# The expert number for the down products is read right behind the next block's up products

**Profile.** The page is one execution under the profiler, slowest core; times in us unless marked ns, Lnnn a source line. Parts: engine busy times, 40 slices in busy tenths (PEclk is TensorE's granted clock), DMA queues, the critical chain, the costliest instruction groups (busy, mean ns, idle before and its releaser), DMA issues. The chain is left out here.

```text
span 3592.9 us, 43145 instructions
## 1 busy us (share of the span) xinstructions
PE 3255.4 (91%) x15900; PEld 2526.3 (70%) x15901; DVE 1397.0 (39%) x1944; ACT 1087.2 (30%) x1743; POOL 625.9 (17%) x488
## 2 busy tenths in 40 slices
PE   5899999999699999998999998999898599999970
PEld 4677888888589999987888887877787344444430
DVE  6544385486434444433233232344322411111117
ACT  4455211111133333323444443337332011111113
POOL 3110111111322221211101100044321110010004
PEclk8999999999899999998999999999999699999995
DMA  2212211221223333214122211543332456896439
GB/s 112 91 54 70 71 59 59 75 71 49 86 87 81 88 95 80 81 53 179 62 80 74 80 59 72 195 146 119 113 123 94 187 195 243 315 347 235 160 122 374
DMA packets 164060, 443.15 MB, mean 123 GB/s; under 512 B 13360, under 2 KB 70720, under 8 KB 147936
## 3 DMA queue, kind: packets, MB, share of 16 engines
q1 hardware_dynamic: 137760, 345.90, 28.5%
q0 software_dynamic: 16928, 61.52, 4.6%
q10 hardware_dynamic: 9216, 33.56, 2.3%
HBM read 310.12 MB, written 130.81 MB: 123 GB/s over the span
## 5 line engine op out<-in xcount | busy, mean ns | idle before, releaser
L145 PE MATMUL front_pp<-h_hi,front_w_hi 128*128 128x512 f32 (+1 forms) x1152 | 455.9, 396 | 24.9 <-POOL h_lo L483 24.9
L146 PE MATMUL front_pp<-h_lo,front_w_hi 128*128 128x512 f32 (+1 forms) x1152 | 451.6, 392 | 0.0
L147 PE MATMUL front_pp<-h_hi,front_w_lo 128*128 128x512 f32 (+1 forms) x1152 | 451.4, 392 | 0.0
L2159 PE MATMUL moe_pu<-moe_wa,moe_xT 128*128 x832 | 368.6, 596 | 4.6 <-issue 2.9
L583 DVE SCALAR_TENSOR_TENSOR front_work<-front_work,front_taps 128x2048 f32<-128x2048 f32 x120 | 312.5, 2604 | 4.3
L2159 PEld LDWEIGHTS moe_pu<-moe_wa,moe_xT 128*128 128x128 f32 x832 | 158.9, 191 | 205.2 <-issue 205.2
L145 PEld LDWEIGHTS front_pp<-h_hi,front_w_hi 128*128 128x128 f32 (+1 forms) x1152 | 217.2, 189 | 74.7 <-POOL h_lo L483 19.3
L146 PEld LDWEIGHTS front_pp<-h_lo,front_w_hi 128*128 128x128 f32 (+1 forms) x1152 | 217.4, 189 | 48.3 <-issue 1.9
L147 PEld LDWEIGHTS front_pp<-h_hi,front_w_lo 128*128 128x128 f32 (+1 forms) x1152 | 217.1, 188 | 47.2
L487 POOL TENSOR_TENSOR front_w_lo<-front_raw,front_w_hi 128x1024 fp32r<-128x1024 f32 x37 | 110.9, 2998 | 700.9 <-ACT front_w_hi L379 700.9
L2178 PE MATMUL moe_py<-moe_wb,moe_prodT 128*128 x416 | 194.8, 611 | 37.8 <-issue 22.8
(11 more groups left out here) (349 smaller groups left out, 6198.7 us busy)
## 6 DMA issues: line engine op xcount, KB each, us to landing
moe_wa<-in_w_dram SPq DMA_DIRECT2D x32, 2048.0 KB, 10.9
moe_wb<-in_w_dram SPq DMA_DIRECT2D x32, 1024.0 KB, 6.9
y_blocks<-moe_y ACTq DMA_DIRECT2D x52, 512.0 KB, 6.0
mix_gate<-wide SPq DMA_DIRECT2D x48, 512.0 KB, 3.9
wide<-front_work SPq DMA_DIRECT2D x20, 1024.0 KB, 6.5
front_raw<-in_w_blocks_dram SPq DMA_DIRECT2D x37, 512.0 KB, 4.3
kept<-front_work SPq DMA_DIRECT2D x12, 1024.0 KB, 6.4
delta_qkv<-kept SPq DMA_DIRECT2D x48, 256.0 KB, 11.6
```

The lines of the kernel that those rows point to most:

```text
L145: eng.matmul(out, w_hi(k), x_hi(k), start=(k == 0), stop=False)
L146: eng.matmul(out, w_hi(k), x_lo(k), start=False, stop=False)
L147: last = eng.matmul(out, w_lo(k), x_hi(k), start=False, stop=(k == n - 1))
L2159: last = pe.matmul(pu[:, p, :], xT[:, p, k * P:(k + 1) * P], wa[:, bass.ds(slot, 1), k, :].rearrange("p a n -> p (a n)"), start=(k == 0), ...
```

**Old kernel.**

| | us |
|---|---|
| time before, median of 3 runs (3593.42 to 3594.85) | 3593.7 |
| profiled execution, its own time | 3594.54 |
| span of the profile | 3592.9 |
| PE busy in the span | 3255.4 (91%) |
| PE busy, 3150 to 3250 us | 95.85 of 100 |
| up products (L2159), PE busy, x832 | 368.6 |
| down products (L2178), PE busy, x416 | 194.8 |
| idle just before the down products | 37.8, of which issue 22.8 |

**Task.**

```python
N_GROUPS = 4
EXPERTS_PER_GROUP = 8
N_EXPERTS = N_GROUPS * EXPERTS_PER_GROUP
TOP_K = 2
D_EXPERT = 256
EXPERT_BLOCK = 128
...
    def expert_block(args):
        toks, e = args
        xb = xf[toks]
        return (jax.nn.silu(xb @ w1[e]) * (xb @ w3[e])) @ w2[e]

    yb = lax.map(expert_block, (buf_tok.reshape(nb, EXPERT_BLOCK), blk_eid))
```

**Patch.** The read of the expert's number and what is worked out from it, the four waits for the down weights and the slot, leave down(); they now stand between the up products of the next block and the turned product. In the four blocks behind the loop the numbers and slots of the last two blocks are worked out together, behind the last up products.

```diff
-            def down(t, p):
-                ex = expert_of(t)
+            def down(t, p, slot):
                 pe.wait_ge(e["p_copied"], t + 2)
-                slot = slot_of(ex, wb_in)
 
                 pe.wait_ge(e["ya"], t + 1)
                 pe.wait_ge(e["yv"], t + 1)
...
             def both(t, n):
                 up(t + 1, 1 - n % 2)
+
+                slot = slot_of(expert_of(t), wb_in)
                 turn_prod(t, n % 2)
                 turn_x(t + 2, (n + 2) % SLOTS)
-                down(t, n % 2)
+                down(t, n % 2, slot)
...
             both(last * SLOTS, 0)
             both(last * SLOTS + 1, 1)
             up(last * SLOTS + 3, 1)
+            numbers = [expert_of(last * SLOTS + n) for n in (2, 3)]
+            slots = [slot_of(ex, wb_in) for ex in numbers]
             turn_prod(last * SLOTS + 2, 0)
-            down(last * SLOTS + 2, 0)
+            down(last * SLOTS + 2, 0, slots[0])
             turn_prod(last * SLOTS + 3, 1)
-            down(last * SLOTS + 3, 1)
+            down(last * SLOTS + 3, 1, slots[1])
```

**Estimate beforehand.** TensorE was taken to bound the kernel, idling once a block ahead of the down products; 22.8 + 2.7 us of waits, less 2.5, plus 1.2, gave 24 us off 3593.7: 3569.5 us expected, range 3564 to 3580 us.

**Effect.** Change in run time: -0.97%.

The changed kernel takes 3560.3 us (median; 3556.3 to 3562.9) against 3593.7 us: the ratio is 0.9903, with a 95% interval of 0.9889 to 0.9918.

The account below looks back on a forecast made before the run.

Parts of the forecast that it names:

- The cause, sequencer arithmetic behind the copy: Ahead of the down products: TensorE's sequencer works out four weight waits only after the prodT copy, idling about 0.52 us each.
- The waits booked to the weights' DMA are the same thing under another name: Ahead of five down products: 2.7 us of waits booked to DMA are probably the sequencer's own arithmetic.
- The moved work hides behind the up products: Behind the up products: the moved read (0.303 us) and waits should hide, as they do ahead of the next up products.
- What stays behind the copy, the wait for y and the addresses with 0.25 us: Between prodT copy and down products: wait for y and matmul addresses remain, some 0.25 us; downs start at about 3107.65.
- The sum, 24 us: Expert stage: 25.5 us of waits less 2.5 us left, plus 1.2 us from three downs, gives 24 us saved.
- a rest of 0.05 us a block: Ahead of the down products: about 0.05 us of idle time left in each of 49 blocks, 2.5 us.
- The three downs that waited longer for prodT: Three down products with longer waits for prodT gain some 0.4 us each, 1.2 us.
- Nothing elsewhere moves: Rest of the kernel: no time changes outside the down products' late starts, so 3593.7 - 24 = 3569.5 us.

**Why the forecast had the cause right and the size too small.**

The main cause: before, TensorE's sequencer worked out the four weight waits of the down products behind the wait for the copy of the turned product (prodT), and that, with the wait for y that stood behind them, is what made almost every block 0.70 us longer: 12.15 us from one block's turned rows to the next's in most blocks, and 11.45 us after. The change takes both ahead of the wait for the copy. The time fell from 3593.7 to 3560.3 us, ratio 0.9903 (0.9889 to 0.9918).

- **The cause, sequencer arithmetic behind the copy: right.** With only that wait moved past the arithmetic, and nothing else moved, the kernel took 3563.4 us, ratio 0.9914 (0.9899 to 0.9929), nearly all of the gain. With only the read of the expert's number moved, and the waits left behind the copy, it took 3593.9 us, ratio 0.9999 (0.9990 to 1.0008): nothing. The read of 0.30 us had been over 3.7 us ahead of the copy's end already.
- **The waits booked to the weights' DMA are the same thing under another name: right.** The 2.7 us went together with the 22.8 us booked to issue, though nothing was done for the weights.
- **The moved work hides behind the up products: right, but the place was not needed.** In one block the four operations run from 3108.3 to 3108.9 us, under up products that last from 3108.01 us to the transposes at 3114.88 us, and TensorE shows no idle time ahead of the transposes. With the arithmetic left behind the transposes in the program and only put ahead of the wait, it was also done 3 us before the copy ended: the sequencer was that far ahead of the array.
- **What stays behind the copy, the wait for y and the addresses with 0.25 us: in part wrong.** In the changed kernel the wait for y was over 4.2 us ahead of the copy's end in most blocks, and only the addresses were left; the down products began 0.23 us behind the copy, or 0.19 us in the blocks where it ended latest. The sequencer's part behind the copy shrank by 0.70 us a block, from 0.73 to 0.04 us up to the first address operation: 0.59 us of it are the four weight waits and 0.11 us the wait for y.
- **The sum, 24 us: wrong, and here the forecast failed.** It took the idle time shown, 0.5 us a block, as the whole price, counted from the recorded end of the last transpose, and took off 2.5 us for a rest of 0.05 us a block, which no run shows. No rest was left. And the next products need not wait for the recorded end: the transposes start 0.11 us apart but each is recorded as 0.273 us long, so the down products can begin 8 x 0.109 = 0.87 us after the first transpose, 0.16 us or so ahead of the recorded end of the last; in 37 of 49 blocks of the changed kernel they do, and in 11 others, where the copy ends later, at 0.91 or 0.92 us. Before, they began 1.53 us after it in most blocks: 0.66 us too late, of which 0.50 us showed as idle. The down products themselves became 0.04 us shorter (3.53 to 3.50 us up to the next up products), which makes 0.70 us a block, and 52 x 0.70 = 36.4 us. Over the stage 8.9 us of the gain came out of PE's busy time (609.6 to 600.7 us in the stage up to the last down products), 27.6 us out of idle time, 36.5 us together, where the sum had 24 us. Putting one of the four waits back behind the copy shows it from the other side: the stage got 12.6 us longer, 8.6 us of it booked as busy and 4.0 us as idle, so pricing by idle time would have missed two thirds of it.
- **The three downs that waited longer for prodT: undersized.** They gave 12.4 - 10.1 = 2.3 us, not 1.2 us; the same arithmetic stood behind the copy there, and they became 0.70 to 0.80 us shorter each.
- **Nothing elsewhere moves: nearly.** 2.9 us were lost behind the start of the last down products, 1.7 us of them in these products themselves; where the other 1.2 us went stays open. The profiled execution as a whole became 34.2 us shorter.

The Trainium skill, "TensorE: Matmul & The Clock Gate", section "Step-by-step: what each phase is for", states that the next matmul is already queued at the array while one finishes, and that the drain of one overlaps the fill of the next, so that spacing is shorter than duration. The trace agrees: 0.109 us spacing against 0.273 us recorded for the 128-column transposes.

The Trainium skill, "Perfetto Trace Analysis", section "Sequencer-only Instruction (DRAIN, etc)", states that the profile records only the execution of a sequencer instruction, and not its fetch, its wait or what follows it. The trace agrees in part: the four operations are recorded with a median of 0.088 us, 0.35 us together, but start 0.14 to 0.16 us apart and hold the sequencer for 0.59 us in each block. A wait can be recorded all the same: with only the wait for the copy moved past the arithmetic, the sequencer's wait instruction is recorded for 2.91 us and ends 0.04 us behind the copy, and there the measurement decides.

**What to carry to other kernels.**

Where an engine waits for another's result, put the register arithmetic and the waits that have long been met ahead of that wait in its program: here the order against the late wait gave nearly all of the gain, and how far ahead the code stood was worth the rest at most (3560.3 against 3563.4 us). In a trace, a few register operations between the releaser's end and the engine's start are the sign of it, even where the idle time is booked to a DMA. Price such a gap from start to start, with the spacing that the engine reaches back to back, and not from the recorded end of the group before: the transposes here are recorded longer (0.273 us) than they hold up the next (0.109 us), so the first part of a late start looks like busy time.

**What the runs showed of the hardware that was not expected.**

- With only the wait for the copy moved past the arithmetic, TensorE's sequencer finished the four weight waits at 3103.7 us, 3 us ahead of the end of the copy, although ten transposes with their weight loads stand ahead of them in the program. The first of these transposes starts at 3105.81 us, so the sequencer had handed them all over while up products were still running.
- The last down products of the stage took 5.39 us in the changed kernel where they took 3.69 us before. The granted clock over them was 0.69 of full, so partly at 1.2 instead of 2.4 GHz, where it was 1.00 before; TensorE had been idle for 1.96 us ahead of them, and for 2.66 us before the change. With one weight wait put back behind the copy they took 5.39 us too, after 2.22 us of idle time, and with two 3.70 us, after 2.37 us; with only the wait for the copy moved they took 5.39 us after 2.03 us, and with only the read moved 3.70 us after 2.65 us. What decides it was not settled.

```profile
3454.64 5.39 PE L2176 MATMUL moe_py<-moe_wb,moe_prodT 128*128 x8 [1.96 <-ACT moe_prodT L2228]
```

```profile
3491.70 3.69 PE L2178 MATMUL moe_py<-moe_wb,moe_prodT 128*128 x8 [2.66 <-ACT moe_prodT L2226]
```
